# A fourth slot in a weight ring of a two-layer hybrid decoder, with half of GpSimd's descriptor scratch

## The chip, the cores and the metric

The kernel runs on eight cores of one Trainium2 chip. All cores run the same program: each takes one of the eight prompt sequences (2048 rows) and 16 of the 128 sample sequences (128 rows). There is no traffic between the cores. The metric is the device time of the slowest core in microseconds (us). The engines are PE (TensorE, matmuls), DVE (VectorE), ACT (ScalarE), POOL (GpSimd) and SP (SyncE), which here only issues transfers.

## What is computed

Two layers, each a mixer and a feed-forward part. Cut to what matters:

```python
def decoder_layer(x, hist_a, s0, hist_c, p):
    x = layer_norm(ALPHA * x + token_mixers(x, ...), ln1_g, ln1_b)   # z = x @ w_in; four mixers; y @ w_out
    h = jnp.square(jax.nn.relu(x @ w_ff1)) @ w_ff2
    return layer_norm(ALPHA * x + h, ln2_g, ln2_b)

def token_mixers(x, ...):
    z = x @ w_in                                   # 1024 -> 2576 columns
    # A: gated conv3; B: gated linear attention, normalised per head (a power -1/2); 
    # C: GLU, conv31, LayerNorm, swish; D: gMLP with a 128x128 lower triangle
    return jnp.concatenate([y_a, y_b, y_c, y_d], axis=-1) @ w_out
```

w_in has 1024 x 2576 elements, w_out 1024 x 1024, w_ff1 1024 x 4096, w_ff2 4096 x 1024, all float32, for each of the two layers.

## The kernel before

**Blocks.** A core works through eight blocks k: four blocks of 512 rows in layer 0, then the same four in layer 1; the last block of each layer has the 128 sample rows as well. A block has mixer stages ("turn", "lr", "v", "g", ..., "cconv", "csum", "cn"), the output projection ("op"), and the feed-forward stages "up" (x @ w_ff1) and "dn" (@ w_ff2). One list, STAGES, worked out by the planner functions below, holds all stages in one order; each engine's program walks through this list and emits its own part of every stage. So every engine works strictly in list order, and a wait on one holds up everything behind it on that engine. PE mixes the feed-forward stages of block k with the mixer stages of block k+2 (k+1 at the beginning).

**Weights.** Every block needs all weights of its layer again, cut into 23 tiles of about 1 MB in bfloat16: ("m", k, j) are five column groups of w_in, ("f", k, 0) and ("f", k, 1) the halves of w_out, ("f", k, 2) to ("f", k, 17) those of w_ff1 and w_ff2. They pass through two rings of buffers: "mr" (two slots, s_mr) and "fr" (three slots, s_fr, 8 KB of each partition a slot). FRING lists the tiles that go through "fr": three tiles of w_in for block 0, then the 16 feed-forward tiles of each block. tile_before(t) is the tile that had t's slot, DEPTH_OF places earlier in the list; a load waits until PE has made its last use of that tile (last_use).

**Two kinds of load.** float32 weights become bfloat16 in the transfer itself, which only POOL's queue does. In block 0, 17 tiles are cast straight into their slot by POOL (stage "wl", those of cast_in, printed L1611); SP stores them from there as an image in DRAM ("wc", stage "ws", L1699) for the later blocks. Six further tiles of block 0, ("f", 0, 2) to ("f", 0, 7), are cast by POOL from DRAM to DRAM into wc (stage "wy", L1625), and SP loads them from there. The images of layer 1 are made by POOL during layer 0 (stage "wx", L1632). All other loads are plain loads of images on SP's queue (L1694). POOL's queue also carries, in list order with the casts, small powers: L1643 (stage "gn", 1/sqrt for the heads of the linear attention), L1647 (stage "dn1") and L1653 (the two LayerNorms), and loads of rows (stage "xr", L1622).

**SP's queue.** It carries, in list order: the loads of both rings, the stores of finished rows (stage "st", L1758), and the loads of the next rows into the same nine buffers s_acc (stage "al", L1671). An "al" waits until the store out of its buffer has landed.

**Where a load stands in the list.** with_transfers puts the load of the tile that follows t in its slot behind t's last stage, but not earlier than 16 us (in the planner's own stage times) ahead of its first use; direct casts go right behind t's last stage.

**What normalises the heads.** Stage "gn" of block 0: ACT squares, DVE sums (L1421, L1423), POOL takes the power (L1643), DVE multiplies (stage "gnb", L1430). The product frees the only PSUM bank of the attention output, which PE's next "go" matmuls (L927) wait for, and feeds the transposes "gt" (L941).

Of the kernel before, what the change touches and what calls it, by code (L numbers as in the profile page):

```python
# [8 lines left out]
BF16 = mybir.dt.bfloat16  # L9
# [12 lines left out]
WCOLS = 4224  # L22
# [4 lines left out]
def layer(k):  # L27
    return k // NSB
# [10 lines left out]
def nchunks(k):  # L39
    return 5 if has_sample(k) else 4  # L40


def toks(k):
    return [(0, 512, "p")] + ([(512, 128, "s")] if has_sample(k) else [])
# [20 lines left out]
def ff_tiles(k):  # L65

    return PLAIN if has_sample(k) else AHEAD


FRING = [("m", 0, ti) for ti in MORDER[2:]] + [("f", k, j) for k in range(NBLK) for j in ff_tiles(k)]  # L70
# [7 lines left out]
DIRECT = [("f", 0, j) for j in FIRST_CASTS[:2] + FIRST_CASTS[8:]]  # L78
PLACE = {t: ("fr", i) for i, t in enumerate(FRING)}
PLACE.update({t: ("mr", i) for i, t in enumerate(MRING)})  # L80
DEPTH_OF = {"fr": 3, "mr": 2}


def tile_before(tile):
    ring, i = PLACE[tile]
    j = i - DEPTH_OF[ring]
    return None if j < 0 else (FRING if ring == "fr" else MRING)[j]


def tile_after(tile):  # L90
    ring, i = PLACE[tile]
    lst = FRING if ring == "fr" else MRING
    j = i + DEPTH_OF[ring]
    return lst[j] if j < len(lst) else None


def cast_in(tile):

    return tile[:2] == ("m", 0) or tile in DIRECT
# [7 lines left out]
def last_use(tile):  # L107

    kind, k, j = tile
    if kind == "m":  # L110
        t = len(toks(k)) - 1
        return {0: ("g", k, 1, t), 1: ("k", k, t), 2: ("ab", k, 1, t), 3: ("ca", k, 1, t), 4: ("du", k, 1, t)}[j]
    if j < 2:
        return ("op", k, nchunks(k) - 1, j)
    q, r = divmod(j - 2, 4)
    if r < 2:
        return ("up", k, q, r * 4 + 3, len(toks(k)) - 1)
    return ("dn", k, q, r - 2, nchunks(k) - 1)


def first_stage(tile):

    kind, k, j = tile
    if kind == "m":
        return {0: ("lr", k), 1: ("ah", k, 0), 2: ("ac", k, 0), 3: ("cg", k, 0), 4: ("dv", k, 0)}[j]
    if j < 2:
        return ("op", k, 0, j)
    q, r = divmod(j - 2, 4)
    return ("up", k, q, r * 4) if r < 2 else ("dn", k, q, r - 2, 0)


def last_stage(tile):

    kind, k, j = tile
    if kind == "m":
        return {0: ("g", k, 1), 1: ("k", k), 2: ("ab", k, 1), 3: ("ca", k, 1), 4: ("du", k, 1)}[j]
    if j < 2:
        return ("op", k, nchunks(k) - 1, j)
    q, r = divmod(j - 2, 4)
    return ("up", k, q, r * 4 + 3) if r < 2 else ("dn", k, q, r - 2, nchunks(k) - 1)  # L140
# [9 lines left out]
def us_of(stage):  # L150
    t = PE_US.get(stage[0], 0.0)
    if has_sample(stage[1]) and stage[0] in ("lr", "g", "ah", "q", "k", "ac", "ab", "cg", "ca", "du", "up"):
        t *= 1.25
    if stage[0] == "cconv" and stage[2] == 1:
        t = 1.8
    return t
# [234 lines left out]
def with_transfers(stages):  # L391

    first, last = {}, {}
    for t in PLACE:
        first.setdefault(first_stage(t), []).append(t)
        last.setdefault(last_stage(t), []).append(t)
    use, now = {}, 0.0
    for s in stages:
        for t in first.get(s, ()):
            use[t] = now  # L400
        now += us_of(s)
    out, todo, now = [("wl", 0, ("m", 0, 0)), ("wl", 0, ("m", 0, 1)), ("dw", 0)] + [("wl", 0, t) for t in FRING[:3]], [], 0.0
    for s in stages:
        while todo and min(todo)[0] <= now:
            todo.sort()
            t = todo.pop(0)[1]
            out.append(("wl", t[1], t))
        out.append(s)
        now += us_of(s)
        for t in last.get(s, ()):  # L410
            if tile_after(t):
                todo.append((now if tile_after(t) in DIRECT else max(now, use[tile_after(t)] - 16.0), tile_after(t)))
        out += [("ws", 0, t) for t in first.get(s, ()) if t in DIRECT]
        if s[0] == "dn" and 0 < s[1] < NSB and s[2:] in CASTS_AT:
            i = (s[1] - 1) * 8 + CASTS_AT.index(s[2:])
            if i < 23:
                out.append(("wx", s[1], i))
    return out
# [3 lines left out]
CASTS_AT = [(0, 0, 3), (0, 1, 1), (0, 1, 3), (1, 0, 1), (1, 0, 3), (1, 1, 1), (1, 1, 3), (2, 0, 1)]  # L422
CHUNKS = [(k, c) for k in range(NBLK) for c in range(nchunks(k))]
STAGES = with_transfers(with_followers(all_stages()))

ROWS = [({"x0": "turn", "xr": "turn", "nc": "tr"}[s[0]],) + s[1:] for s in STAGES if s[0] in ("x0", "xr", "nc")]
# [154 lines left out]


def write_program(tally):
    nc = bass.Bass("TRN2", target_bir_lowering=False)

    def din(name, shape, dt=F32):
        return nc.dram_tensor(name, shape, dt, kind="ExternalInput")
# [40 lines left out]
    with st:  # L628
# [17 lines left out]
        def at(name, *key):  # L646

            return name, tally.at(name, key)

        def mk(name, n, dt):  # L650
            return Buf(st.enter_context(nc.sbuf_tensor("s_" + name, [128, n], dt)), n, 0, n)
# [4 lines left out]
        ymix = mk("ymix", 8 * NTX, BF16)  # L656
        hbuf = mk("hbuf", 12 * 512, BF16)
        accr = [mk("acc%d" % i, 1024, F32) for i in range(NACC)]
        ring = {"fr": [mk("fr%d" % i, 4096, BF16) for i in range(3)], "mr": [mk("mr%d" % i, WCOLS, BF16) for i in range(2)]}
        lngs = [mk("lng%d" % i, 2048, F32) for i in range(2)]  # L660
        rows = [mk("row%d" % i, 1024, BF16) for i in range(2)]
        sring = [mk("sring%d" % i, 512, F32) for i in range(2)]
# [49 lines left out]
        def bank_no(*key):  # L712
            return (tally.known or tally).where.get(key, 0)
# [4 lines left out]
        def got(*key):  # L718

            return at("full%d" % bank_no(*key), *key)  # L720
# [14 lines left out]
        def slot_of(tile):  # L735
            r, i = PLACE[tile]
            d = DEPTH_OF[r]
            return "%s%d" % (r, i % d), ring[r][i % d]
# [917 lines left out]
        def sync(sp):  # L1656
            for stage, k, *a in STAGES:
                l, s = layer(k), scr[k]
# [23 lines left out]
                elif stage == "wl" and not cast_in(a[0]):  # L1682
                    tile, = a
                    n, name = wcols(tile), slot_of(tile)[0]
                    before = tile_before(tile)
                    sp.wait_ge(*got(*last_use(before)))
                    if cast_in(before):
                        sp.wait_ge(*at(slot_of(before)[0] + "s", before))
                    t0 = (tile[0], 0, tile[2])
                    if l or not cast_in(t0):  # L1690
                        sp.wait_ge(*at("wx%d" % (image_of(tile) % 23), l))
# [70 lines left out]
        with nc.Block() as block:  # L1762
            block.tensor(lambda e: tensor(Port(e, sems)))
            block.scalar(lambda e: scalar(Port(e, sems)))
            block.vector(lambda e: vector(Port(e, sems)))
            block.gpsimd(lambda e: gpsimd(Port(e, sems)))
            block.sync(lambda e: sync(Port(e, sems)))
# [3 lines left out]
def build_program():  # L1771
    tally = Tally()
    write_program(tally)
    return write_program(Tally(tally))
# [106 lines left out]
```

## Time and profile before

| | |
|---|---|
| three runs, us | 1815.11, 1954.44, 2057.3 (median 1954.44) |
| span of the profiled execution, slowest core (core 6) | 1805.5 us |
| spans of the eight cores | 1788.5 to 1805.5 us |
| PE busy | 1635.3 us (91%) |
| DVE, ACT, POOL busy | 853.4 us, 712.2 us, 150.4 us |
| DMA queue 1 (SP), share of the 16 DMA engines | 39.7% |
| DMA queue 0 (POOL), share of the 16 DMA engines | 25.3% |

The span runs from the first to the last instruction of the slowest core. The profiled execution's span of 1805.5 us lies 9.6 us under the lowest of the three runs. Busy shares are averages over the whole span; the rows further down are read stretch by stretch. "PE waits for X" means that PE stood idle and that X was what came last.

### The profile page before, as it was taken

How to read it: one execution, taken by the hardware profiler on the slowest of the kernel's cores; microseconds unless marked ns; L12 is line 12 of the kernel's file. 1: busy time of each engine (PE TensorE's matmuls, PEld its weight loads, DVE VectorE, ACT ScalarE, POOL GpSimd, SP SyncE). 2: the span in 40 equal slices, each digit the busy share in tenths (PEclk: the TensorE clock that was granted, in tenths of full speed). 3: DMA queues.
4: the chain of work that ended last, by engine and by line, in shares of the span. 5: the costliest groups of instructions: out<-in, count | busy, mean ns of one | idle time of the engine just before them, and what ended most of it. 6: DMA issues, size and time to landing. Idle time of an engine off the chain costs nothing.

```text
span 1805.5 us, 28185 instructions; the slowest of 8 cores (1788.5 to 1805.5 us)
## 1 busy us (share of the span) xinstructions
PE 1635.3 (91%) x9238; PEld 810.5 (45%) x9238; DVE 853.4 (47%) x1796; ACT 712.2 (39%) x1314; POOL 150.4 (8%) x172
## 2 busy tenths in 40 slices
PE   5777999998986899999999998999989899999996
PEld 2333444444442444444454453454445444444453
DVE  3534535543663245653555344553525663256325
ACT  3244344352431353534452263433533342436233
POOL 1201011110110010110101001000100100000000
PEclk9888999999998999999999999999999999999998
DMA  9999678877779349997898448422753345234332
GB/s 188 217 137 218 201 136 186 181 179 225 160 146 172 85 134 250 219 180 158 267 190 168 91 146 272 157 105 92 218 184 121 110 161 197 97 123 161 125 131 82
DMA packets 103564, 296.51 MB, mean 164 GB/s; under 512 B 16960, under 2 KB 67040, under 8 KB 79328
## 3 DMA queue, kind: packets, MB, share of 16 engines
q1 hardware_dynamic: 49056, 238.72, 39.7%
q0 software_dynamic: 53664, 55.64, 25.3%
q8 instruction: 79, 1.29, 0.3%
q14 instruction: 61, 0.50, 0.1%
q10 hardware_dynamic: 704, 0.35, 0.1%
HBM read 312.88 MB, written 68.62 MB: 211 GB/s over the span
## 4 chain that ended last, share of the span: by engine, by line
PE 70%; DMA 9%; DVE 9%; issue 7%; ACT 4%; POOL 0%; DVEq 0%; another core or an unknown queue 0%; ACTq 0%; SPq 0%; POOLq 0%
PE pst L801 44%; PE pst L1051 23%; DVE s_acc L1298 3%; DMA s_fr<-w_in 2%; DMA s_mr<-wc 2%; DMA x<-s_acc 2%; DMA s_fr<-wc 1%; DMA ngs<-scr 1%; ACT s_sring L1258 1%; PE pst L1032 1%; DMA yp<-s_acc 1%; ACT L1220 1%; ACT s_ymix L1227 1%; DVE s_hbuf L1586 1%; DVE s_acc L1301 0%
## 5 line engine op out<-in xcount | busy, mean ns | idle before, releaser
L1051 PE MATMUL pst<-s_fr,s_hbuf 128*128 128x512 bf16 x2176 | 509.5, 384 | 17.4 <-DMA s_fr<-wc 13.0
L801 PE MATMUL pst<-s_xbF,s_fr 128*128 128x512 bf16 (+1 forms) x2560 | 506.2, 350 | 6.0 <-ACT s_sring L1258 5.0
L801 PEld LDWEIGHTS pst<-s_xbF,s_fr 128*128 128x128 bf16 x2560 | 229.1, 98 | 242.7 <-issue 15.7
L1051 PEld LDWEIGHTS pst<-s_fr,s_hbuf 128*128 128x128 bf16 x2176 | 210.6, 99 | 262.0 <-issue 39.3
L1258 ACT ACTIVATE s_sring<-pst 128x512 f32<-128x512 f32 x320 | 168.7, 531 | 395.8 <-PE pst L801 325.7
L801 PE MATMUL pst<-s_xbM,s_mr 128*128 128x512 bf16 (+3 forms) x1280 | 255.1, 349 | 26.5 <-ACT scr L1194 13.4
L1593 DVE SCALAR_TENSOR_TENSOR s_acc<-s_acc,pst 128x512 f32<-128x512 f32 x204 | 139.1, 685 | 204.3 <-PE pst L1051 204.1
L801 PEld LDWEIGHTS pst<-s_xbM,s_mr 128*128 128x128 bf16 (+1 forms) x1280 | 114.1, 98 | 152.3 <-issue 39.2
L1586 DVE TENSOR_TENSOR s_hbuf<-s_sring 128x512 bf16<-128x512 f32 x120 | 73.3, 611 | 151.6 <-ACT s_sring L1258 151.6
L801 PE MATMUL pst<-s_mr,s_ymix 128*128 128x512 bf16 x544 | 128.2, 384 | 5.9 <-ACT s_ymix L1227 5.9
L1261 ACT ACTIVATE s_hbuf<-s_sring 128x512 bf16<-128x512 f32 x200 | 113.1, 566 | 18.6 <-ACT s_sring L1258 0.4
L801 PE MATMUL pst<-scr,s_diagC 128*128 128x512 bf16 (+1 forms) x620 | 118.5, 349 | 0.0
L1653 POOL TENSOR_TENSOR s_fst<-s_fst,s_cNH 128x1 f32<-128x1 f32 x68 | 54.7, 804 | 723.4 <-DVE s_fst L1291 723.4
L1073 ACT ACTIVATE s_junk<-s_acc 128x512 bf16<-128x512 f32 x136 | 85.2, 626 | 59.6 <-DVE s_acc L1571 36.7
L1571 DVE SCALAR_TENSOR_TENSOR s_acc<-s_acc,pst 128x512 f32<-128x512 f32 x68 | 46.6, 686 | 99.8 <-PE pst L801 48.0
L1301 DVE SCALAR_TENSOR_TENSOR s_acc<-s_acc,s_fst,s_lng 128x1024 f32<-128x1024 f32 x68 | 87.3, 1284 | 13.1 <-DVE s_acc L1298 12.6
L1298 DVE SCALAR_TENSOR_TENSOR s_acc<-s_acc,s_fst,s_lng 128x1024 f32<-128x1024 f32 x68 | 87.3, 1284 | 1.5 <-DVE s_fst L1291 0.3
L801 PEld LDWEIGHTS pst<-s_mr,s_ymix 128*128 128x128 bf16 x544 | 53.4, 99 | 70.4 <-issue 9.4
L801 PEld LDWEIGHTS pst<-scr,s_diagC 128*128 128x128 bf16 x620 | 56.6, 97 | 59.8
L1595 DVE SCALAR_TENSOR_TENSOR s_acc<-s_acc,pst 128x512 f32<-128x512 f32 x68 | 46.7, 686 | 73.3 <-PE pst L1051 73.1
L801 PE MATMUL pst<-s_mr,s_xbM 128*128 128x256 bf16 x512 | 65.1, 283 | 9.3 <-DMA s_mr<-wc 8.7
L1548 DVE CAST scr<-scr 128x512 bf16<-128x512 f32 (+1 forms) x20 | 7.7, 387 | 127.5 <-ACT scr L1208 127.5
(164 smaller groups left out, 1233.2 us busy)
## 6 DMA issues: line engine op xcount, KB each, us to landing
s_fr<-wc SPq DMA_DIRECT2D x118, 1024.0 KB, 6.9
s_mr<-wc SPq DMA_DIRECT2D x42, 1024.0 KB, 10.8
wc<-w_ff POOLq DMA_DIRECT2D x22, 1024.0 KB, 35.6
wc<-s_fr SPq DMA_DIRECT2D x13, 1024.0 KB, 10.1
s_fr<-w_ff POOLq DMA_DIRECT2D x10, 1024.0 KB, 11.7
x<-s_acc SPq DMA_DIRECT2D x17, 512.0 KB, 4.8
s_acc<-x SPq DMA_DIRECT2D x17, 512.0 KB, 6.9
s_acc<-xp SPq DMA_DIRECT2D x16, 512.0 KB, 11.1
```

The lines of the kernel that those rows point to most:

```text
L801: ins = pe.e.matmul(out, lhsT, rhs, start=start and i == 0, stop=stop and i == len(pieces) - 1, **kw)
L1051: ins = pe.e.matmul(b.c(0, 512), hidden(k, q, hc, c * 128, 128), w.c(hc * 512, 512), start=hc == 0, stop=hc == 7)
L1073: act.e.activation(junk.c(0, 512), a.c(0, 512), AF.Square, accum_out=stat(k, w, c).c(2 + ch, 1)).then_inc(*up("sq", k, w, c, ch))
L1258: act.e.activation(r.c(0, tn), bank("up", k, q, hc, t).c(0, tn), AF.Relu).then_inc(*free("up", k, q, hc, t))
L1261: act.e.activation(hidden(k, q, hc, t0, tn), r.c(0, tn), AF.Square).then_inc(*up("hid_a", k, q, hc, t))
L1298: dve.e.scalar_tensor_tensor(x.c(0, 1024), x.c(0, 1024), f.c(12, 1), g.c(0, 1024), ALU.subtract, ALU.mult).then_inc(*up("nb", k, w, c))
L1301: dve.e.scalar_tensor_tensor(x.c(0, 1024), x.c(0, 1024), f.c(14, 1), g.c(1024, 1024), ALU.mult, ALU.add).then_inc(*up("nx", k, w, c))
L1571: dve.e.scalar_tensor_tensor(x.c(0, 512), x.c(0, 512), ALPHA, bank("op", k, c, ch).c(0, 512), ALU.mult, ALU.add, accum_out=stat(k, 0, c).c ...
L1586: dve.e.tensor_tensor(hidden(k, q, hc, t0, tn), x, x, ALU.mult).then_inc(*up("hid_v", k, q, hc, t))
L1593: ins = dve.e.scalar_tensor_tensor(x.c(0, 512), x.c(0, 512), 1.0 if q else ALPHA, bank("dn", k, q, ch, c).c(0, 512), ALU.mult, ALU.add)
L1595: ins = dve.e.scalar_tensor_tensor(x.c(0, 512), x.c(0, 512), 1.0, bank("dn", k, q, ch, c).c(0, 512), ALU.mult, ALU.add, accum_out=stat(k, ...
L1653: pool.e.tensor_tensor(f.c(14, 1), f.c(13, 1), cNH.c(0, 1), ALU.pow).then_inc(*up("nr", k, w, c))
```

## The change

DEPTH_OF and the list of buffers give the "fr" ring a fourth slot. [...] The planner gets one more entry to place, the first tile of the fourth slot, at most 16 us (planner's time) ahead of its use, and SP's code for a load skips the waits where the slot had no tile before.

```diff
-DEPTH_OF = {"fr": 3, "mr": 2}
+DEPTH_OF = {"fr": 4, "mr": 2}
...
     out, todo, now = [("wl", 0, ("m", 0, 0)), ("wl", 0, ("m", 0, 1)), ("dw", 0)] + [("wl", 0, t) for t in FRING[:3]], [], 0.0
+    todo.append((max(0.0, use[FRING[3]] - 16.0), FRING[3]))
...
-    nc = bass.Bass("TRN2", target_bir_lowering=False)
+    nc = bass.Bass("TRN2", target_bir_lowering=False, dynamic_dma_scratch_size=8192)
...
-        ring = {"fr": [mk("fr%d" % i, 4096, BF16) for i in range(3)], "mr": [mk("mr%d" % i, WCOLS, BF16) for i in range(2)]}
+        ring = {"fr": [mk("fr%d" % i, 4096, BF16) for i in range(4)], "mr": [mk("mr%d" % i, WCOLS, BF16) for i in range(2)]}
...
-                    sp.wait_ge(*got(*last_use(before)))
-                    if cast_in(before):
-                        sp.wait_ge(*at(slot_of(before)[0] + "s", before))
+                    if before:
+                        sp.wait_ge(*got(*last_use(before)))
+                        if cast_in(before):
+                            sp.wait_ge(*at(slot_of(before)[0] + "s", before))
```

The order of PE, DVE and ACT does not change, and neither does the order of SP's 282 stages: the same tiles are loaded at the same places in the list. What changes on SP is which slot a load goes to and what it waits for. One such place, before: the rows around the end of block 1 (bracketed are the semaphores waited for; full0 to full7 are raised by PE, acs by a landed store, nx by DVE, wx by a landed image; a semaphore whose value was already seen isn't waited for again).

```order
L1671 DMA s_acc5<-xp 128x1024 [waits acs5]
L1671 DMA s_acc6<-xp 128x1024 [waits acs6]
L1671 DMA s_acc7<-xs 128x1024 [waits acs7]
L1694 DMA s_fr2<-wc 128x4096 [waits full7]
L1694 DMA s_mr0<-wc 128x4224 [waits full1,wx0]
L1694 DMA s_fr0<-wc 128x4096 [waits full7]
```

The same place of the changed kernel (its line numbers are one or two higher):

```order
L1672 DMA s_acc5<-xp 128x1024 [waits acs5]
L1672 DMA s_acc6<-xp 128x1024 [waits acs6]
L1672 DMA s_acc7<-xs 128x1024 [waits acs7]
L1696 DMA s_fr2<-wc 128x4096 [waits full7]
L1696 DMA s_mr0<-wc 128x4224 [waits full1,wx0]
L1696 DMA s_fr3<-wc 128x4096 [waits full7]
```

Nothing moved: the two weight loads stand behind the same row loads. The value of full7 that they wait for is an earlier one, that of the tile four places back.

POOL's first rows of DMA and power, before (the changed kernel has the same rows with line numbers one higher; x3 and x2 are counts):

```order
L1611 DMA s_fr0<-w_in 128x8x512
L1611 DMA s_fr1<-w_in 128x8x512
L1611 DMA s_fr2<-w_in 128x8x512
L1611 DMA s_mr0<-w_out 128x8x512 [waits full0,mr0s]
L1611 DMA s_mr1<-w_out 128x8x512 [waits full1,mr1s]
L1625 DMA wc<-w_ff1 128x8x512 x3
L1625 DMA wc<-w_ff2 128x8x512 x2
L1625 DMA wc<-w_ff1 128x8x512
L1643 TENSOR_TENSOR scr1<-scr1,s_cNH 128x8 [waits gvar]
```

Ahead of these stand three more casts (two tiles of w_in into s_mr, and s_wsT), so that 14 transfers lie ahead of the first power of stage "gn".

Later in block 0 POOL's direct casts each stand one tile earlier. Before:

```order
L1611 DMA s_fr0<-w_ff1 128x8x512 [waits full7]
L1611 DMA s_fr1<-w_ff2 128x8x512 [waits full7]
L1622 DMA s_row0<-xp 128x1024 [waits full0]
L1622 DMA s_row1<-xp 128x1024 [waits full1]
L1611 DMA s_fr2<-w_ff2 128x8x512 [waits full7]
L1611 DMA s_fr0<-w_ff1 128x8x512 [waits full7,fr0s]
```

Changed:

```order
L1612 DMA s_fr1<-w_ff1 128x8x512 [waits full7]
L1612 DMA s_fr2<-w_ff2 128x8x512 [waits full7]
L1612 DMA s_fr3<-w_ff2 128x8x512 [waits full7]
L1623 DMA s_row0<-xp 128x1024 [waits full0]
L1623 DMA s_row1<-xp 128x1024 [waits full1]
L1612 DMA s_fr0<-w_ff1 128x8x512 [waits full7]
```

The third cast has moved ahead of two loads of rows; each of the ten casts into "fr" now waits for the tile that the cast before it used to wait for.

## Rows read from the trace of the kernel before

**Rows 1.** The page: span, and busy time of PE

```profile
span 1805.5 us, 28185 instructions; the slowest of 8 cores (1788.5 to 1805.5 us)
...
PE 1635.3 (91%) x9238; PEld 810.5 (45%) x9238; DVE 853.4 (47%) x1796; ACT 712.2 (39%) x1314; POOL 150.4 (8%) x172
```

**Rows 2.** Waits of PE: us in total, times, longest

```profile
PE pst L801 <- DMA s_mr<-wc: 15.3, 4, 6.3
...
PE pst L1051 <- DMA s_fr<-wc: 13.0, 3, 5.8
```

**Rows 3.** The chain that ended last, its DMA pieces: start us, us, what

```profile
126.70 12.89 DMA s_mr<-wc
...
425.09 10.20 DMA s_mr<-wc
...
679.94 10.24 DMA x<-s_acc
...
690.67 9.92 DMA s_fr<-wc
...
1100.07 11.04 DMA x<-s_acc
...
1111.64 9.60 DMA s_fr<-wc
...
1293.49 10.38 DMA yp<-s_acc
...
1305.62 15.24 DMA s_mr<-wc
```

**Rows 4.** Timeline of SP, 675 to 705: start us, us, what

```profile
680.35 8.42 SPq L1671 DMA_DIRECT2D s_acc<-xp  x2
...
690.67 0.39 SPq L1694 DMA_DIRECT2D s_fr<-wc  x1
```

**Rows 5.** Timeline of POOL, 1 to 100: start us, us, what, idle before

```profile
4.64 2.65 POOL L1611 DMA_DIRECT2D s_fr<-w_in  x3
37.53 0.88 POOL L1611 DMA_DIRECT2D s_mr<-w_out  x1 [30.24 <-PE pst L801]
46.11 0.87 POOL L1611 DMA_DIRECT2D s_mr<-w_out  x1 [7.70 <-PE pst L801]
46.97 5.28 POOL L1625 DMA_DIRECT2D wc<-w_ff  x6
73.60 1.67 POOL L1643 TENSOR_TENSOR scr<-scr,s_cNH 128x8 f32<-128x8 f32 x1 [21.35 <-DVE scr L1423]
```

**Rows 6.** POOL's transfers one by one: KB, us from issue to landing

```profile
s_fr<-w_in POOLq DMA_DIRECT2D x1, 1024.0 KB, 56.9
...
s_fr<-w_in POOLq DMA_DIRECT2D x1, 1024.0 KB, 73.7
...
s_mr<-w_out POOLq DMA_DIRECT2D x1, 1024.0 KB, 57.2
...
s_mr<-w_out POOLq DMA_DIRECT2D x1, 1024.0 KB, 59.3
...
DMA to landing us min/median/max: 70.5/108.5/149.3
```

**Rows 7.** The page's part 3, POOL's queue: packets, MB, share

```profile
q0 software_dynamic: 53664, 55.64, 25.3%
```

**Rows 8.** Timeline of PE, 60 to 180: start us, us, what, idle before

```profile
77.63 0.27 PE L927 MATMUL pst<-scr 128*128 128x256 bf16 x1 [1.52 <-DVE scr L1430]
...
80.19 3.04 PE L801 MATMUL pst<-s_xbM,s_fr 128*128 128x512 bf16 x8 [1.72 <-DMA s_fr<-w_in]
```

**Rows 9.** Stretches: us, PE PEld DVE ACT POOL busy, PEclk, DMA share, GB/s

```profile
200.00:225.00 25.00, 24.71 (x141) 11.49 (x140) 16.70 (x39) 6.48 (x12) 4.42 (x3) 1.00 0.43 158
```

**Rows 10.** Timeline of POOL, 0 to 400: start us, us, what, idle before

```profile
246.56 0.89 POOL L1611 DMA_DIRECT2D s_fr<-w_ff  x1 [13.72 <-PE pst L1051]
250.28 0.56 POOL L1622 DMA_DIRECT2D s_row<-xp  x1 [2.84 <-PE pst L841]
```

## The prediction

> **What bounds the kernel now.** I read the page first: PE is busy 1635.3 of 1805.5 us [rows 1], so 170 us at most are to be had from better feeding, and any gap on PE that is new comes on top. Then the waits of PE, for those that weights cause: 13.0 us in three waits for the "fr" ring's loads and 15.3 us in four for the "mr" ring's [rows 2]. Then the chain that ended last, for what lies before those loads. At all the late ones the picture is one: a row store is on its way, and only when it has landed does a weight load start. The store at 679.94 takes 10.24 us, the "fr" load is issued at 690.67; the store at 1100.07 takes 11.04, the load is issued at 1111.64; the store at 1293.49 takes 10.38 us, and an "mr" load follows at 1305.62 [rows 3]. The timeline of SP shows why: the row loads (L1671) occupy the queue from 680.35 to 690.25, because the last of them waits for the store out of its buffer, and the weight load stands behind them [rows 4]. The slot was not what was missing. Finally the start, where POOL's queue matters: its timeline, and each of its transfers' time to landing [rows 5, 6].
>
> **The fourth slot: what it removes.** Each "fr" load now waits for the tile four places back rather than three, so SP may issue it one tile earlier. But the list order on SP is the same, place by place, and the three long waits come from "al" rows ahead of the load. At 690.67 the load of the changed kernel is issued just as late, because s_acc7 waits for the same store; so too at 1111.64, and at 1305.62, where the critical load goes to "mr", whose depth stays two. Bounds: at best all 13.0 us of "fr" waits go [rows 2]; at worst nothing, since loads elsewhere land early enough already. I take 0, because for the waits that I can place (690.67 and 1111.64) the releaser is the store and not PE, and the third "fr" wait lies behind the store of 1293.49. A loss is possible as well, if SP's earlier loads share the DMA engines with a load that is urgent; since they are issued in the same order behind each other, I price it at 0, with a bound of one such load, 9.6 us [rows 3].
>
> **The direct casts.** Ten of them go one tile earlier, and one passes two row loads on POOL. That one now waits for the tile that released the cast at 246.56, issues in 0.89 us, and the first row load comes at 250.28 because of PE [rows 10]: hidden, with 2.8 us to spare. Were that cover gone, the rows would come as late as the cast, some 0.9 us. Price 0.
>
> **The instructions added.** The list order of SP has the same stages in the same places, so no load is added. Skipping two waits costs nothing. Price 0.
>
> **Half the scratch: what it adds.** This is the part that I think matters. At the start POOL issues 14 transfers before its first power. The last six (wc<-w_ff) are issued back to back from 46.97 within 5.28 us, 0.88 each, without a stall [rows 5]. When do the older ones land? The three into s_fr are issued from 4.64 at steps of 0.88; the second lands at 5.5 + 56.9 = 62.4, the third at 6.4 + 73.7 = 80.1. Those of w_out land at 37.5 + 57.2 = 94.7 and 46.1 + 59.3 = 105.4, the first of the six at 47.0 + 70.5 = 117.5, the last at 51.3 + 149.3 = 200.6 [rows 5, 6]. So at 52 us ten are in flight: two of s_fr, two of w_out, six to wc. The reserve of before held ten without a stall. How many does half of it hold? Call the number N. From the rows N is at least 5, half of ten; if the old reserve held many more, N may be 9 or above, and nothing changes. I take 7, the middle of 5 and 9.
>
> A POOL that finds no room must wait for its oldest transfer. With N = 7 the sixth of the wc transfers, number 14, needs number 7 landed, which is the first of w_out, at 94.7. It is issued in 0.88 us, so POOL reaches the power of "gn" at 95.6 rather than at 73.60 [rows 5]: 22.0 us late. Queued behind it on POOL are the next powers (L1647, L1643). Who waits: DVE, which works in list order and stands at "gnb" (L1430), and through it PE, whose matmuls at L927 start 4.0 us after the power, at 77.63 [rows 8]; they would start at 99.6. Less than a microsecond later PE now has to wait 1.72 us for the last tile of w_in, until 80.19 [rows 8]; that wait vanishes in the new gap. Net 22.0 - 1.7 = 20.3 us.
>
> Is it won back? PE is then bound by its own chain again. The "mr" load at 126.70 is issued when PE is done with the tile before and takes 12.89 us [rows 3]; it moves along with PE, and POOL's transfers still fill the DMA engines until 200.6, so I give it no gain (bound: 6 us, half of it, if the older traffic is thinner by then). From 200 to 225 PE is busy 24.71 of 25 us at a DMA share of 0.43 [rows 9]: there is no slack left in which a delay could hide. I take nothing back.
>
> [...] What the rows show first: POOL's queue moved 53664 packets with 55.64 MB, 1037 bytes each [rows 7], which is one packet for each row of 512 bfloat16; a 1024 KB tile of 128 x 8 such rows is then 64 packets for each of the 16 DMA engines. [...]
>
> **The sum.** The span is 1805.5 us; the lowest of the three runs is 1815.1, and I take the profiled execution as such a run, with 9.6 us around the span. 1815.1 + 20.3 + 0 + 0 = 1835.4 us, so 1835. The median of the three runs shown, 1954.4, is 139 us above, though the kernel was the same.
>
> **The rivals.**
> A. *The stall doesn't occur.* Half the reserve still holds 9 or more transfers, or a descriptor covers more than I think. [...] Against it: 64 packets per engine and tile. Time 1815. [...]
> B. *The stall ends earlier.* With N = 8 number 14 waits for the third s_fr tile (80.1): POOL reaches the power at 81.0, 7.4 us late, 5.7 net, 1821. If room comes free packet by packet, it lies between that and my case.
> C. *The stall is deeper: slower by over 2%.* With N = 6 number 14 waits for 105.4, POOL is 32.7 us late, 31.0 net: 1846. With N = 5 it waits for 117.5: 44.8 late, 43.1 net: 1858, 2.4% over 1815.1. It decides from 36 us net, that is from POOL coming free after 111 us. Against it: N = 5 says that the old reserve was full at exactly ten.
> D. *SP runs ahead and wins.* If the "fr" waits all went (13.0) and two of the "mr" loads behind them came 5 us earlier, without a stall, it would be 1792. Against it: the "al" rows stand where they stood. Faster by over 2% would need 1779.
>
> **How the numbers follow.** My case (a net delay of 10 to 26 us from the stall): 0.55. A: 0.17. B: 0.12. C: 0.12, of which 0.10 slower by over 2%, other late waits included. D: 0.04. So faster by over 2% 0.03, within 2% 0.87, slower 0.10; 2% (36 us) is about what a measurement of this kernel can tell from no change. The likeliest case's own range is 1822 to 1850: from B's upper half to 4 us over N = 6. The unknown costs alone reach from 1802 (A with the 13.0 us of "fr" waits) to 1858 (N = 5). Beside them stands what no edit makes: three runs of one kernel lie between 1815.1 and 2057.3 us, and the median of three may fall high again as it did before. The range on record therefore goes up to the median before plus the same 20 us, 1975.
>
> **What the changed profile would show.** POOL's L1625 rows no longer within 5.3 us: the last three issued at about 62, 80 and 95 us. The first L1643 at about 96 instead of 73.60, with no wait for DVE ahead of it. PE idle about 20 us before L927, and no wait for s_fr<-w_in right behind it. Everything after 130 us as before, some 20 us later. The pairs "store, then weight load" of [rows 3] still in the chain, with the waits of [rows 2] for s_fr<-wc still near 13 us. The prediction is wrong if POOL issues all six as before (A), if the first power comes after 111 us (C), or if the weight loads near 710 and 1130 us start before the stores have landed (D).

## The result and the profile after

| | before | after |
|---|---|---|
| median of the runs of this comparison, us | 1884.78 (1812.61 to 2057.3, 4 runs) | 1837.13 (1829.53 to 2092.35, 4 runs) |
| ratio of like runs, 95% interval | | 1.0125 (1.008 to 1.0169) |
| span of the profiled execution, us | 1805.5 | 1834.0 |
| PE busy, us | 1635.3 | 1631.8 |

The ratio leaves out the executions of 1954.44, 2057.3 and 2092.35 us (in the last the cores of one die had a granted clock of 0.80, those of the other 0.96), so the two medians above can't be compared with each other. In like runs the change makes the kernel 1.25% slower, 22.7 us on 1815.1; that is less than 2%.

The page of the changed kernel: PE's share is 2 points lower, and part 2 shows where: in the first four slices of 40, most in the second, 46 to 92 us (before, the PE line began with 5777). The trace holds fewer matmul records of PE (x9063) than weight loads (x9238), so its 1631.8 us of busy time are a little short.

```profile
span 1834.0 us, 28009 instructions; the slowest of 8 cores (1817.1 to 1834.0 us)
...
PE 1631.8 (89%) x9063; PEld 812.7 (44%) x9238; DVE 853.5 (47%) x1796; ACT 711.9 (39%) x1314; POOL 150.2 (8%) x172
...
PE   4466999997996789999999998999989889899996
```

The timeline of POOL in the changed kernel, 0 to 200 us, which answers to [rows 5] (start us, us, what, in brackets the idle time before):

```profile
37.01 0.88 POOL L1612 DMA_DIRECT2D s_mr<-w_out  x1 [29.72 <-PE pst L802]
45.74 0.89 POOL L1612 DMA_DIRECT2D s_mr<-w_out  x1 [7.85 <-PE pst L802]
46.62 2.61 POOL L1626 DMA_DIRECT2D wc<-w_ff  x3
59.07 0.87 POOL L1626 DMA_DIRECT2D wc<-w_ff  x1 [9.84 <-issue]
78.09 0.87 POOL L1626 DMA_DIRECT2D wc<-w_ff  x1 [18.16 <-issue]
93.65 0.87 POOL L1626 DMA_DIRECT2D wc<-w_ff  x1 [14.69 <-issue]
94.53 1.69 POOL L1644 TENSOR_TENSOR scr<-scr,s_cNH 128x8 f32<-128x8 f32 x1
```

Three transfers go out at once, then one at a time, each after a wait that the profile can name only as "issue". The landings of older transfers explain all three. Answers on single transfers of POOL in the changed kernel (us from issue to landing), for the second and third cast into s_fr and the first of w_out:

```profile
s_fr<-w_in POOLq DMA_DIRECT2D x1, 1024.0 KB, 53.3
...
s_fr<-w_in POOLq DMA_DIRECT2D x1, 1024.0 KB, 71.4
...
s_mr<-w_out POOLq DMA_DIRECT2D x1, 1024.0 KB, 56.3
```

The second cast into s_fr lands at 5.5 + 53.3 = 58.8 us, and transfer 12 goes out at 59.07; the third lands at 6.4 + 71.4 = 77.8, and transfer 13 goes out at 78.09; the first of w_out lands at 37.0 + 56.3 = 93.3, and transfer 14 goes out at 93.65. Each waits for the landing of the transfer seven before it.

The timeline of PE in the changed kernel, 60 to 200 us, beside [rows 8]:

```profile
97.27 0.37 PE L928 MATMUL pst<-scr 128*128 128x256 bf16 x1 [24.47 <-DVE scr L1431]
...
98.52 3.60 PE L802 MATMUL pst<-s_xbM,s_fr 128*128 128x512 bf16 x8
...
160.80 3.34 PE L802 MATMUL pst<-s_xbM,s_mr 128*16 128x512 bf16 x8 [8.86 <-DMA s_mr<-wc]
```

PE stands 24.47 us in front of the attention matmuls (1.52 before), and the wait for s_fr<-w_in right behind them (1.72 us in [rows 8]) is gone. This is the slowest core; over the eight cores that stand is 18.6 to 24.5 us, 20.9 on average, where it was 1.5 on each. Last, the waits of PE for weights and the DMA pieces of the chain that ended last, which answer to [rows 2] and [rows 3]:

```profile
PE pst L802 <- DMA s_mr<-wc: 15.8, 3, 8.9
...
PE pst L1052 <- DMA s_fr<-wc: 11.7, 3, 6.4
```

```profile
145.19 15.48 DMA s_mr<-wc
...
704.53 11.37 DMA x<-s_acc
...
716.38 8.45 DMA s_fr<-wc
...
1121.19 9.26 DMA x<-s_acc
...
1130.99 11.18 DMA s_fr<-wc
...
1314.87 9.61 DMA yp<-s_acc
...
1326.21 15.86 DMA s_mr<-wc
```

The pairs "store, then weight load" are the same three, the stores 21 to 25 us later and the loads 19 to 26. The waits for the ring that got a fourth slot are 11.7 us where they were 13.0; averaged over the eight cores they are 12.9 where they were 12.5.

### The profile page after: what moved, and what is told of

The parts are those of the page before. It is cut to its first block, busy times and chain, and to the rows that moved or that the text cites. A ratio compares the mean times of both kernels' runs of the same rounds, so it can differ in the third digit from the quotient of the medians.

```text
span 1834.0 us, 28009 instructions; the slowest of 8 cores (1817.1 to 1834.0 us)
## 1 busy us (share of the span) xinstructions
PE 1631.8 (89%) x9063; PEld 812.7 (44%) x9238; DVE 853.5 (47%) x1796; ACT 711.9 (39%) x1314; POOL 150.2 (8%) x172
## 3 DMA queue, kind: packets, MB, share of 16 engines
q0 software_dynamic: 53664, 55.64, 25.5%
## 4 chain that ended last, share of the span: by engine, by line
PE 67%; issue 10%; DVE 9%; DMA 7%; ACT 5%; POOL 1%; DVEq 0%; ACTq 0%; SPq 0%; POOLq 0%
PE pst L802 42%; PE pst L1052 22%; DVE s_acc L1299 3%; DMA s_mr<-wc 2%; DMA x<-s_acc 2%; DMA s_fr<-wc 1%; DMA ngs<-scr 1%; ACT s_sring L1259 1%; DMA s_cvec<-cvec 1%; PE pst L1033 1%; ACT L1221 1%; ACT s_ymix L1228 1%; DMA yp<-s_acc 1%; DVE s_hbuf L1587 0%; DVE s_acc L1302 0%
## 5 line engine op out<-in xcount | busy, mean ns | idle before, releaser
L1052 PE MATMUL pst<-s_fr,s_hbuf 128*128 128x512 bf16 x2112 | 505.4, 386 | 20.2 <-DMA s_fr<-wc 11.7
L802 PEld LDWEIGHTS pst<-s_xbF,s_fr 128*128 128x128 bf16 x2560 | 229.1, 98 | 243.3 <-issue 17.2
L802 PE MATMUL pst<-s_mr,s_xbM 128*128 128x256 bf16 x512 | 64.8, 282 | 8.1 <-DMA s_mr<-wc 6.9
## 6 DMA issues: line engine op xcount, KB each, us to landing
wc<-s_fr SPq DMA_DIRECT2D x13, 1024.0 KB, 11.2
s_acc<-xp SPq DMA_DIRECT2D x16, 512.0 KB, 12.5
```

The lines of the kernel that those rows point to most:

```text
L802: ins = pe.e.matmul(out, lhsT, rhs, start=start and i == 0, stop=stop and i == len(pieces) - 1, **kw)
L1052: ins = pe.e.matmul(b.c(0, 512), hidden(k, q, hc, c * 128, 128), w.c(hc * 512, 512), start=hc == 0, stop=hc == 7)
```

## The experiments

The theory: the loss is POOL's stall in its first transfers, caused by the halved scratch alone; the fourth slot is worth nothing, because the loads that PE waits for are held up by their place in SP's list. The rivals: the slot's earlier loads and casts cost the time by sharing the DMA engines; or the slot does gain some 12 us and the stall hides it. The scratch, or reserve, is the value of dynamic_dma_scratch_size; the kernel before doesn't set it, and 16384 is the author's figure for it, which no run shows. All ratios below are against the kernel before, measured beside it on the same chip; its median there was 1812.1 to 1815.8 us. Sums of waits are those of the slowest core unless a text says "averaged over the eight cores"; one core's sum differs from another's by several us in the same execution (12.8 to 19.3 us for s_mr<-wc before), so small changes in them say little.

### Half the scratch alone

```diff
 # the kernel before, three slots
-    nc = bass.Bass("TRN2", target_bir_lowering=False)
+    nc = bass.Bass("TRN2", target_bir_lowering=False, dynamic_dma_scratch_size=8192)
```

In this run and in the two with other sizes SP's code also has the test for a slot that had no tile before, which never comes true with three slots.

> The kernel before with three slots, and only the descriptor scratch halved to 8192. Theory (the stall of POOL is the whole loss, the fourth slot does nothing): as the changed kernel, 20 to 23 us slower than before, ratio 1.011 to 1.013; POOL issues its transfers 12, 13 and 14 at about 60, 79 and 94 us and reaches its first power at about 95 us. Rival (the earlier loads and casts of the fourth slot cost the time, by sharing the DMA engines with urgent loads): ratio near 1.000, all six L1625 transfers within 5.3 us.

Measured: 1830.89 us, ratio 1.0101 (1.0078 to 1.0124). Its timeline of POOL has the same picture:

```profile
59.76 0.87 POOL L1625 DMA_DIRECT2D wc<-w_ff  x1 [7.25 <-issue]
76.80 0.87 POOL L1625 DMA_DIRECT2D wc<-w_ff  x1 [16.17 <-issue]
90.97 0.87 POOL L1625 DMA_DIRECT2D wc<-w_ff  x1 [13.30 <-issue]
91.85 1.69 POOL L1643 TENSOR_TENSOR scr<-scr,s_cNH 128x8 f32<-128x8 f32 x1
```

The halved scratch alone costs 18.3 us (0.0101 x 1812), and the rival of the slot's traffic is out as the main cause. The ratio lies just under the expected 1.011 to 1.013, and the last two transfers and the power came some 3 us earlier than expected. The interval overlaps that of the whole change (1.008 to 1.0169), so no part of the loss has to be the slot's.

### Three casts moved behind the powers, with four slots and with three

```diff
     for j in FIRST_CASTS[2:8]:
-        later(19.0, "wy", 0, j)
+        later(19.0 if j in FIRST_CASTS[2:5] else 38.0, "wy", 0, j)
```

In the changed kernel (e2_late_casts):

> The changed kernel (four slots, scratch 8192), with the last three of the six DRAM-to-DRAM casts moved on POOL's queue behind the second power of stage gn, so that at most seven transfers are in flight when the powers are due. Theory: POOL's first power is back at about 74 us and the time at that of the kernel before, ratio 0.998 to 1.002, since the slot itself is worth 0. Rival 1 (the slot is worth the 12 us of waits for s_fr and was masked by the stall): ratio 0.993 or less. Rival 2 (the earlier loads cost): ratio over 1.004 with the power on time.

Measured: 1810.83 us, ratio 0.9994 (0.9982 to 1.0005). The wait for room is still there, but no power stands behind it any more (the timeline of POOL):

```profile
49.47 2.61 POOL L1626 DMA_DIRECT2D wc<-w_ff  x3
76.34 1.67 POOL L1644 TENSOR_TENSOR scr<-scr,s_cNH 128x8 f32<-128x8 f32 x1 [24.25 <-DVE scr L1424]
...
85.43 1.79 POOL L1626 DMA_DIRECT2D wc<-w_ff  x2
94.68 0.87 POOL L1626 DMA_DIRECT2D wc<-w_ff  x1 [7.46 <-issue]
```

The same move in the kernel before, with three slots and the scratch of 16384:

> The kernel before (three slots, scratch 16384) with the same three DRAM-to-DRAM casts moved behind the powers as in e2_late_casts: the control for it. Theory (neither the move nor the slot is worth anything): ratio 0.998 to 1.002. Rival (the move of the casts gains by itself and hid a cost of the slot in e2_late_casts): ratio 0.997 or less.

Measured: 1809.68 us, ratio 0.9996 (0.998 to 1.0012). The move is worth nothing by itself, and four slots against three at an unchanged lead is 0.9994 against 0.9996: the slot is worth nothing that can be measured, which by the two intervals means less than some 4 us either way. The 12 us of the rival are out. (The two kernels also differ in the reserve; that a gain of the slot is just undone by the smaller one wasn't tested.) PE waits 10.7 us for s_fr<-wc with four slots and 10.3 with three.

### Other sizes of the scratch

Three slots, and 6144 or 9216 in place of 8192 in the first experiment's edit.

> Three slots, scratch 6144. If room goes by whole transfers in proportion to the scratch, five fit: transfer 14 waits until transfer 9, the first of L1625, has landed, at about 117 us; the first power comes at about 118 us, 44 late, 43 net: ratio 1.023 to 1.027. Rival (room comes free packet by packet): transfer 14 is issued several us before transfer 9 lands, the first power at 106 to 112 us, ratio 1.017 to 1.021. Rival (a small scratch costs something per transfer besides): single L1625 rows longer than 0.88 us.

> Three slots, scratch 9216: by whole transfers of 65 packets an engine and room in proportion, eight fit. Transfer 14 then waits for transfer 6, the third cast into s_fr, which lands at about 78 to 80 us; the first power comes at 79 to 81 us instead of 74 to 76, about 5 us late, and 3 to 6 us net: ratio 1.001 to 1.004. Rival (a step between 8192 and 16384 elsewhere, for instance a ring that only counts in powers of two, so that 9216 acts as 8192): first power at about 92 us, ratio 1.010.

Measured with 6144: 1847.12 us, ratio 1.0192 (1.0171 to 1.0214); with 9216: 1817.65 us, ratio 1.003 (1.001 to 1.005). The timeline of POOL with 6144:

```profile
4.64 1.78 POOL L1611 DMA_DIRECT2D s_fr<-w_in  x2
23.14 0.89 POOL L1611 DMA_DIRECT2D s_fr<-w_in  x1 [16.72 <-issue]
...
114.38 0.87 POOL L1625 DMA_DIRECT2D wc<-w_ff  x1 [13.59 <-issue]
115.27 1.69 POOL L1643 TENSOR_TENSOR scr<-scr,s_cNH 128x8 f32<-128x8 f32 x1
```

Now even the sixth transfer waits, until the first has landed (issued at 1.84, 21.0 us to landing, so 22.8; the sixth goes out at 23.14), and number 14 goes out at 114.38, when number 9 has landed (issued at 47.0, 67.1 us to landing, so 114.1). That is five in flight, and whole ones: both go out some 0.3 us after a landing, and with room by the packet they would have gone out earlier. With 9216:

```profile
45.68 3.47 POOL L1625 DMA_DIRECT2D wc<-w_ff  x4
62.15 0.87 POOL L1625 DMA_DIRECT2D wc<-w_ff  x1 [13.00 <-issue]
78.71 0.87 POOL L1625 DMA_DIRECT2D wc<-w_ff  x1 [15.70 <-issue]
79.60 1.69 POOL L1643 TENSOR_TENSOR scr<-scr,s_cNH 128x8 f32<-128x8 f32 x1
```

One more goes out at once, eight are in flight, and number 14 follows the landing of number 6 (6.4 + 72.0 = 78.4). So 6144, 8192 and 9216 bytes hold 5, 7 and 8 transfers. If each takes the same part of the reserve, that part is more than 1024 bytes (six do not fit into 6144) and at most 1152 (eight fit into 9216), an estimate from these three counts; at 1152 bytes each, 14 of them take 16128. The 65 packets an engine of the expectation for 9216 can be counted: the 53664 packets of POOL's queue, as many in every run, are 1024 for each of its 46 weight tiles, 128 for each of 26 loads of rows, 1024 for each of two loads of s_wsT, and 16 more of 4 bytes for each of these 74 transfers. Shared out evenly over the 16 DMA engines, that is 64 and one for a tile.

| scratch, bytes | transfers in flight | first power, us | idle of PE before the attention matmuls, us | ratio |
|---|---|---|---|---|
| 16384 (before) | 10 seen | 73.60 | 1.52 | 1 |
| 9216 | 8 | 79.60 | 6.55 | 1.003 |
| 8192 | 7 | 91.85 | 22.65 | 1.0101 |
| 6144 | 5 | 115.27 | 44.18 | 1.0192 |

The expectation for 6144 missed in its ratio (1.023 to 1.027 expected), though the power came as late as forecast. The timeline of PE shows what was won back. It stands long at the same place, but there is no DMA wait at the start of the next block (171.39), where the slowest core waited 6.27 us in the kernel before:

```profile
118.00 0.37 PE L927 MATMUL pst<-scr 128*128 128x256 bf16 x1 [44.18 <-DVE scr L1430]
...
171.39 1.89 PE L801 MATMUL pst<-s_xbM,s_mr 128*16 128x512 bf16 x8
...
177.38 1.09 PE L850 MATMUL pst<-scr,s_gw 16*128 16x512 f32 x2 [2.25 <-ACT scr L1099]
```

44.18 - 1.52 of new idle, less the 1.72 of the next wait, less 6.27 here, is 34.7 us; measured are 34.8 (0.0192 x 1812). Averaged over the eight cores the stand is 42.2 us, and the wait at the start of the block 1.2 where it was 7.0. The weight load for it is asked for some 40 us later, when the DMA engines have less to do: their share from 150 to 200 us is 0.58 with 6144 and 1.01 before.

### A longer lead for the s_fr loads, with four slots and with three

```diff
-                todo.append((now if tile_after(t) in DIRECT else max(now, use[tile_after(t)] - 16.0), tile_after(t)))
+                todo.append((now if tile_after(t) in DIRECT else max(now, use[tile_after(t)] - (LEAD if PLACE[t][0] == "fr" else 16.0)), tile_after(t)))
...
+LEAD = 30.0
```

Four slots, scratch 8192, late casts (e4_late_casts_lead30):

> As e2_late_casts, and the planner may place the loads of the s_fr ring up to 30 us ahead of their use instead of 16, so that the loads which stood behind the row loads (al) on SP's queue now stand ahead of them. Theory (those waits come from the place in the list): the three waits of PE for s_fr<-wc, 11.7 to 13.0 us together, go; time 10 to 13 us under the kernel before, ratio 0.993 to 0.995. Rival (the DMA engines are short of time there, and the next load, of s_mr, is late instead): ratio 0.998 to 1.001, with the waits for s_mr<-wc grown from 15 to over 22 us.

Three slots, scratch 16384, casts as before:

> The kernel before (three slots, scratch 16384), and only the planner's lead for loads of s_fr raised from 16 to 30 us. Theory (a lead needs a free slot; with three slots the load's place is set by the last use of the tile before, which near the row stores is still behind them): part of the waits for s_fr<-wc stays, 5 us or more, and the ratio is 0.997 to 1.001, above that of e4_late_casts_lead30. Rival (the list order alone does it, the fourth slot is not needed): the waits for s_fr<-wc go as in e4_late_casts_lead30 and the ratio is the same 0.998 or less.

Measured with four slots: 1808.34 us, ratio 0.9978 (0.9964 to 0.9992). With three: 1826.73 us, ratio 1.0086 (1.0054 to 1.0117). The wait row for s_fr<-wc is gone from both kernels' lists, and in both that for s_mr<-wc has grown; first four slots, then three:

```profile
PE pst L803 <- DMA s_mr<-wc: 29.4, 6, 8.6
```

```profile
PE pst L802 <- DMA s_mr<-wc: 30.1, 5, 15.2
```

So my theory held for the s_fr loads, and the rival for the sum: the wait passed on to the other ring, and 4 us were gained instead of 10 to 13. Averaged over the eight cores the waits for s_fr<-wc go from 11.2 us (e2_late_casts) to none and those for s_mr<-wc from 17.3 to 26.2.

For three slots the expectation was wrong in kind: I had thought that part of the s_fr waits would stay. They went, and the price was paid elsewhere. The timeline of SP with three slots:

```profile
110.30 0.32 SPq L1695 DMA_DIRECT2D s_fr<-wc  x1
110.71 1.34 SPq L1700 DMA_DIRECT2D wc<-s_mr  x1
130.84 0.32 SPq L1695 DMA_DIRECT2D s_mr<-wc  x1
```
With three slots SP has no slot for the early load of s_fr, stands in front of it until 110.30, and the store of s_mr behind it comes at 110.71; it was at 94.82 in the kernel before, and at 93.57 with the same lead and four slots. The store takes 20.06 us, and only then can the load into its slot go, at 130.84. At the start of the next block, where this load is needed, PE waits 12.0 us averaged over the eight cores (7.0 before). But all its waits for weights together are no longer than before, 35.8 us against 36.1 on that average, so this isn't the 15.6 us of loss (0.0086 x 1812). The rest of the queue is late as well: DVE's waits for rows of s_acc are 65.4 us on the slowest core where they were 51.8, and PE's waits for DVE on s_acc 16.2 where they were 5.3. That accounts for 11 us on that core; where the others arise isn't shown.

A lead of 22 us instead of 30, otherwise as e4_late_casts_lead30:

> As e4_late_casts_lead30 with a lead of 22 us instead of 30 for s_fr (s_mr stays at 16). Theory (what counts is only whether the load stands ahead of the row loads; some do at 22): waits for s_fr<-wc under 6 us, those for s_mr<-wc 20 to 28 us, ratio 0.997 to 1.000. Rival (30 us was too early, and shorter leads leave the DMA engines free for the loads of s_mr): ratio 0.995 or less.

Measured: 1810.19 us, ratio 0.9971 (0.9957 to 0.9985), which can't be told from 30 us. The waits for s_fr<-wc were 0.3 us and those for s_mr<-wc 39.3, more than the 20 to 28 that I had expected; averaged over the eight cores they are 32.2, where 30 us of lead had 26.2. That these 6 us don't show in the time says that the sum of PE's waits for weights alone doesn't settle which kernel is faster. The rival (0.995 or less) is out.

### The row loads later

In e4_late_casts_lead30:

```diff
-                later(11.0, "al", *CHUNKS[a])
+                later(16.0, "al", *CHUNKS[a])
```

> As e4_late_casts_lead30 (four slots, late casts, lead 30), and the row loads (al) placed 16 us behind the last dn stage of their chunk instead of 11, so that more weight loads of both rings, s_mr too, stand ahead of them. Theory (the stall at the row stores is SP's order, and moved from s_fr to s_mr in e4): the 29.4 us of waits for s_mr<-wc fall to 20 or less and the ratio to 0.992 to 0.996. Rival (the rows are then late for the op stages): waits of DVE L1573 on the row loads grow, ratio 0.998 or more.

Measured: 1808.92 us, ratio 0.9993 (0.9974 to 1.0013). The ratio is the rival's (0.998 or more) and not the theory's (0.992 to 0.996), and of the waits both things came: PE's waits for s_mr<-wc fell to 17.3 us, and DVE's for rows of s_acc rose from 45.8 us (24.7, 19.7 and 1.4) in the kernel with a lead of 30 to 64.8 (35.6, 26.9 and 2.3). The rows are needed as much as the weights, and moving them gains nothing.

### The longer lead for both rings, with four slots and with three

In e4_late_casts_lead30 and in its counterpart with three slots:

```diff
-                ... use[tile_after(t)] - (LEAD if PLACE[t][0] == "fr" else 16.0)) ...
+                ... use[tile_after(t)] - LEAD) ...
```

Four slots, scratch 8192, late casts (e9_lead30_both):

> As e4_late_casts_lead30 (four slots, late casts), with the lead of 30 us for the loads of s_mr as well as s_fr. Theory (the loads of s_mr took over the wait of those of s_fr because they kept their place behind the row loads): now both stand ahead, waits of PE for s_mr<-wc fall under 20 us, those for s_fr<-wc stay gone, ratio 0.992 to 0.996. Rival (SP then stands at loads whose slot is not yet free and holds up the row stores and loads behind them): DVE L1573's waits for the rows grow beyond 60 us and the ratio is 1.000 or more.

The same in three slots and the scratch of 16384:

> The control for e9_lead30_both: the same late casts and lead of 30 us for both rings, but three slots and the scratch of 16384 as before. Theory (the longer lead is only worth something with a fourth slot to put the load into; with three, SP stands in front of loads whose slot is still in use): ratio 1.004 to 1.012, at least 1.3% above e9_lead30_both. Rival (the lead alone does it): ratio 0.993 or less.

Measured with four slots: 1794.44 us, ratio 0.9904 (0.9877 to 0.9931), faster than the kernel before and the changed one, though by less than 2% of the former. With three: 1815.93 us, ratio 1.0012 (0.9991 to 1.0033), under the 1.004 to 1.012 that I had expected. Page and waits of PE of the four-slot kernel, and two waits of PE with three slots:

```profile
span 1784.4 us, 28009 instructions; the slowest of 8 cores (1774.9 to 1784.4 us)
...
PE pst L803 <- DMA s_mr<-wc: 11.8, 2, 9.7
PE pst L803 <- DMA s_fr<-w_in: 4.6, 3, 2.2
...
PE pst L843 <- DVE s_acc L1573: 8.0, 3, 4.8
```

```profile
PE pst L802 <- DMA s_mr<-wc: 19.4, 3, 12.0
...
PE pst L842 <- DVE s_acc L1572: 16.8, 4, 4.8
```

With four slots there is no row for s_fr<-wc, and DVE's waits for rows are 53.7 us (29.8, 22.7 and 1.2) against 51.8 before (30.2, 21.0 and 0.6), so that the rival is out. The row loads still occupy SP's queue for one long piece. The timeline of SP, 655 to 700, beside [rows 4]:

```profile
656.87 0.32 SPq L1697 DMA_DIRECT2D s_fr<-wc  x1
...
664.28 0.32 SPq L1697 DMA_DIRECT2D s_mr<-wc  x1
...
670.94 7.65 SPq L1673 DMA_DIRECT2D s_acc<-xp  x2
680.11 0.33 SPq L1673 DMA_DIRECT2D s_acc<-xs  x1
680.53 0.39 SPq L1697 DMA_DIRECT2D s_fr<-wc  x1
```

What differs is what the loads behind that piece are needed for: between 640 and 760 us PE waits for no tile of either ring, where in the kernel before it waited for the load at 690.67.

With three slots the waits for s_fr<-wc are gone too and those for s_mr<-wc are 19.4 us, but what was won there is lost on the rows: DVE waits 69.6 us for them (34.8, 32.7 and 2.1), and PE 16.8 us for DVE on s_acc, where it was 5.3 before. Averaged over the eight cores, three slots against four have 18.4 against 11.3 us of waits for s_mr<-wc and 17.2 against 7.3 for DVE on s_acc: 17 us of the 19.6 between them (0.0108 x 1815).

The fourth slot is worth 0.9904 against 1.0012 here, 1.1%, a little less than the 1.3% that I had expected. At a lead of 16 us it was worth nothing.

## Why the prediction was right, and where not

**The step that failed: from the sum to a time beside the one before.** The sum was made on 1815.1, the lowest of the three runs shown. The time that the forecast stands beside is their median, 1954.4: 1835 for it says faster by 6% (119 us), and the kernel became slower by 22.7 us (ratio 1.0125, interval 1.008 to 1.0169; 1829.53, 1835.53 and 1838.74 us against 1812.61 and 1815.11). The prediction saw the 139 us between 1815.1 and 1954.4, wrote that the kernel was the same in both, left them out of the sum and put them into the range alone, up to 1975. The runs show that these 139 us belong to neither kernel; what could be forecast is the difference of like runs, and that difference was 20.3 us, ratio 1.0112. The range of the likeliest case, 1822 to 1850, holds the time and would have been enough.

That the 1835 itself lies so near the runs is in part luck. The sum takes the profiled execution, with its span of 1805.5 us, for the run of 1815.1, "with 9.6 us around the span". In every run whose spans are on record the time is 1.5 to 1.6 us above the span of the slowest core, so the profiled execution was one of about 1807 us (an estimate from these two numbers), and the sum on it would have been 1827. For the same reason the two profiled spans, 28.5 us apart, overstate the change.

**The bound of the late waits: right.** The load that follows the "al" rows is issued behind them in the changed kernel as well, at 716.38 and 1130.99, and the waits for s_fr<-wc are 11.7 us for 13.0. The price of 0 for the slot stands in the pair of kernels with late casts, 0.9994 and 0.9996. That the place in SP's list is what holds them is shown by the kernels with a longer lead, with three slots and with four, where they go.

**The direct casts and the skipped waits: no cost seen.** The kernel of e2_late_casts has them all and is at 0.9994.

**The stall: right in place and mechanism; that N was 7 was in part luck.** The rows bounded N by 5 from below only, and 7 was taken as the middle of 5 and 9; the trace shows 7. The last three transfers were forecast for 62, 80 and 95 us and went out at 59.07, 78.09 and 93.65; the first power for 96 and came at 94.53. That a POOL without room waits for the whole of its oldest transfer was assumed, and four pairs of landing and issue show it (58.8 and 59.07, 77.8 and 78.09, 93.3 and 93.65 here, 114.1 and 114.38 with 6144).

No row speaks for 7 apart from the middle, and what one transfer takes up in the reserve no trace shows directly. The counts with the other sizes bound it, as the estimate above has it: more than 1024 and at most 1152 bytes, which gives 7 for 8192 and no other number.

Rival A, the six casts back to back, is out: the last three went out at 59.07, 78.09 and 93.65. The 64 packets an engine and tile speak against it only if each packet takes up room of its own; that was the author's assumption, and no row showed it.

Rivals B and C were the right answers to other sizes, 9216 and 6144: their delays of the power, 7.4 and 44.8 us by the rows of before, came as 6.0 and 41.7 (79.60 and 115.27 less 73.60).

**The step "is it won back", taken as 0: not refuted.** The "mr" load at the start of the next block, which I had moving along at its 12.89 us, took 15.48, and PE waited 8.86 us there for 6.27. But the cores differ by as much among themselves: 5.5 to 9.0 us before and 5.7 to 8.9 after, on average 7.0 and 7.3. So the 2.6 us are no cost that is shown, and the 2.4 us between the 20.3 of the sum and the 22.7 measured (0.0125 x 1815.1) lie inside the interval of 14.5 to 30.7; the kernel with the scratch alone had 18.3. With a longer stall (6144) this wait falls to 1.2 us on average, which gives back 5.8; the bound that I had set was 6.

**Rival D: not by this change, but by one beside it.** I gave SP's running ahead 0.04, since the list order stood. With the order changed too, the kernel with the slot is 17 us under the kernel before (0.0096 x 1815.8).

## What to carry to other kernels

A buffer more paid here only where the list let a load use it (1.1% with a lead of 30 us for both rings, nothing that could be measured with one of 16 us): before adding a slot, look whether the late load waits for its buffer or for something ahead of it on its queue, and move the load together with the slot. What the reserve held here was a number of whole transfers in flight, 5, 7 or 8 at 6144, 8192 or 9216; before halving such a reserve, count how many transfers POOL's queue has in flight at its largest burst and when the oldest of them land, and keep short operations that others wait for out of the rows behind the burst. A stall can be moved to where nothing stands behind it: here that gave the 20 us back (1810.83 us against 1830.89 with the reserve halved alone). And when a kernel's runs spread, forecast the difference of like runs and not a time beside a median.

## What the runs showed that was not expected

A longer lead for s_fr alone is harmful without the slot for it: the same 30 us gave 0.9978 with four slots and 1.0086 with three, though PE's waits for the loads in question went in both. A wait that is taken away can pass on: with four slots and that lead, averaged over the eight cores, 11.2 us of s_fr went and 8.9 came back at s_mr. And fewer waits for weights are not yet a faster kernel. PE's waits for weights on the slowest core were 39.9 us before. They fell to 23.3 with the row loads later, to 26.6 with the lead for both rings in three slots, and to 20.2 with that lead in four; but in the first two the rows came late instead (64.8 and 69.6 us of DVE's waits, 51.8 before), and the time stayed. Only in the last, where the rows were hardly later (53.7), did it fall.
